# Hybrid attention and pooling layer on eight cores: five more weight slots for the first kind of core, and its second batch of weights read after the first values are turned

### What does this kernel compute?

```python
h = rms_norm(x, norm_gain)
proj = jnp.einsum('bsd,de->bse', h, w_in)                 # (B, S, 16384)
q, k, v, z_attn, u_pool, z_pool, gates = jnp.split(proj, splits, axis=-1)
q, k = rms_norm(q per head), rms_norm(k per head)
for g, (window, dilation) in enumerate(((128, 1), (512, 4), (2048, 16))):
    o_g, lse_g = dilated_window_attention(partial_rope(q[:, :, g]), partial_rope(k[:, :, g]), v[:, :, g],
                                          window, dilation)
attn = sum(softmax(lses) * outs)
y_attn = (attn * silu(z_attn)) @ w_branch_attn
pool = concat((causal_mean(u_g, 2**(g+1)) - u_g) @ pool_maps[g]) * pool_scale
y_pool = (pool * silu(z_pool)) @ w_branch_pool
x = x + (sigmoid(g1) * y_attn + sigmoid(g2) * y_pool) @ w_out
```

### Which lines change?

Only for the first kind: five weight slots are added, in the bytes of the x buffers xs3 to xs7. Blocks with index 8 to 95 use these five and slots 0 to 2 in turn, instead of slots 0 to 7. Block 8 waits until all of x is scaled, and block 9, with all that follow it, until the values of head 0 of dilations 1 and 4 have been turned by DMA. In STEPS the last pieces of the values of the first two groups (index 1 and 4) now come ahead of those of the other blocks. For all kinds the model of the DMA queues gets another rate for turning DMAs, which the build uses to order instructions.

```diff
--- before.py
+++ after.py
@@ -28,7 +28,7 @@
 NCST = 124
 
 
-STEPS = [[i] for i in range(8)] + [[0, 1, 2], [3, 4, 5], [6, 7], [0, 1, 2]]
+STEPS = [[i] for i in range(8)] + [[0, 1, 2], [3, 4, 5], [6, 7], [1], [4]]
 
 
 class Buf:
@@ -316,17 +316,19 @@
 
     def ring_add(self, eng, p, size):
         self.ring_move()
-        self.rings[eng].append([size, p])
+        turn = self.TURN[eng] if size > 0 else (424.0, 0.06)
+        self.rings[eng].append([abs(size), p, turn])
         self.ring_plan()
 
     def ring_move(self):
         busy = [e for e, q in self.rings.items() if q]
-        for e in busy:
-            self.rings[e][0][0] -= (self.t - self.ring_t) * self.rate(e, busy)
+        rates = [(e, self.rate(e, busy)) for e in busy]
+        for e, r in rates:
+            self.rings[e][0][0] -= (self.t - self.ring_t) * r
         self.ring_t = self.t
 
     def rate(self, e, busy):
-        return 16 * self.TURN[e][0] / sum(self.TURN[k][1] for k in busy)
+        return 16 * self.rings[e][0][2][0] / sum(self.rings[k][0][2][1] for k in busy)
 
     def ring_plan(self):
         self.ring_n += 1
@@ -630,6 +632,10 @@
         wsl += [wt[:, 2048 * i:2048 * i + 2048].rearrange("p (k n) -> p k n", n=128) for i in range(8)]
     for i in range(len(wsl)):
         B_w.append(S.buf(f"w{i}", OW + 4096 * i, OW + 4096 * (i + 1)))
+    if not NH:
+        for i in range(8, 13):
+            wt, b, _ = one(f"w{i}", com.lo[f"xs{i - 5}"][1], [128, KC, 128], BF16)
+            wsl.append(wt), B_w.append(b)
     X = OW + 8 * 4096
 
     NXS, NKST, NVST = 8, 6, 7 if HL == 128 else 6
@@ -818,7 +824,7 @@
 
     W = [dict(ev=Ev()) for _ in WO]
     E_x = {(c, j): Ev() for c in range(NCH) for j in range(8)}
-    NFIRST = 16 if NH else 0
+    NFIRST = 16 if NH else 96
     wtake = [0]
 
     def loader():
@@ -826,11 +832,21 @@
         for k, key in enumerate(WO):
             if k == NFIRST:
                 pos = 0
-            if k >= NFIRST:
+            if NH:
+                pos %= 8 if k >= NFIRST else 16
+            elif 8 <= k < NFIRST:
+                pos = (8, 9, 10, 11, 12, 0, 1, 2)[k % 8]
+            else:
                 pos %= 8
             yield ("acq", P_w[pos])
             first = []
             at_c = {0: (0, 2), 1: (0, 5), 4: (1, 0), 6: (2, 0)} if NH else {0: (0, 2), 1: (0, 5), 7: (1, 4)}
+            if not NH and k == 8:
+                yield ("wait", E_sc)
+            if not NH and k == 9:
+                for ev in E_turn:
+                    yield ("wait", ev)
+                first = [B_v0[0], B_v1[0]]
             if k in at_c:
                 yield ("wait", E_x[at_c[k]])
                 first = [B_xs[xpos[at_c[k]]]]
@@ -1292,7 +1308,7 @@
                         drop(w)
 
 
-    E_tabb = [Ev(), Ev()]
+    E_tabb, E_turn = [Ev(), Ev()], [Ev(), Ev()]
     E_pad0, E_pad = Ev(), Ev()
     E_hk, E_hv = [Ev() for _ in range(NHEAD)], [Ev() for _ in range(NHEAD)]
     E_k2a, E_v2a = [Ev() for _ in range(NHEAD)], [Ev() for _ in range(NHEAD)]
@@ -1361,7 +1377,7 @@
         F.fire(E_hk[h])
 
     def load_v(h, i):
-        yield ("dma", "sp", 524e3, lambda s: s.dma_start_transpose(
+        yield ("dma", "sp", -524e3, lambda s: s.dma_start_transpose(
             out=v2[i][:, 0:16, :], in_=v2d[h]), [B_v2d[(h, c)] for c in HALO], [B_v2[i]], f"lv{i}", 4.8)
         F.fire(E_hv[h])
 
@@ -1461,10 +1477,12 @@
         t0 = 16 if g == 2 and NH else 0
         V["vi"], V["vs"], V["B_v"] = vi, vt, B_v
         yield ("wait", e)
-        yield ("dma", "sp", 300e3, lambda s: s.dma_start_transpose(
+        yield ("dma", "sp", -300e3, lambda s: s.dma_start_transpose(
             out=vt[:, t0:t0 + tiles, :], in_=vT[ti][:, 0:128 * tiles]), [B_vT[ti]], [B_v], f"tv{g}{vi}", 4.8)
         F.release(P_vT, ti)
         F.fire(V["ev"])
+        if h == 0 and g < 2:
+            F.fire(E_turn[g])
 
     def queries(g, h, Q):
         w = yield from take("b", BQ + 8 * g + h)
```

### Where does the old version spend its time?

One profiled execution on the slowest core, in us unless ns is written; L12 is line 12 of the kernel. 1 busy time (PEld: TensorE's weight loads), 2 busy tenths in 40 slices (PEclk: granted clock), 3 DMA queues, 4 the chain that ended last, 5 costly groups with the idle time before them and its releaser, 6 DMA issues.

```text
span 1481.3 us, 24419 instructions; the slowest of 8 cores (1464.7 to 1481.3 us)
## 1 busy us (share of the span) xinstructions
PE 1425.9 (96%) x8806; PEld 841.8 (57%) x8806; DVE 653.6 (44%) x1025; ACT 487.0 (33%) x935; POOL 96.5 (7%) x174
## 2 busy tenths in 40 slices
PE   3796999999999999999999999999999999999997
PEld 1364666556665665655656555555555555555554
DVE  5675665465565555655546574321212121212221
ACT  4643554444545455453554221111111111110000
POOL 1210000000000000000000000000000000000000
PEclk9998999999999999999999999999999999999999
DMA  9739344443343434434444334343433434346963
GB/s 232 196 58 114 59 69 72 68 81 66 57 70 66 83 67 68 72 67 68 67 81 75 64 64 81 58 71 58 72 66 64 70 59 72 58 70 146 222 176 112
DMA packets 80991, 127.36 MB, mean 86 GB/s; under 512 B 44512, under 2 KB 52704, under 8 KB 80864
## 3 DMA queue, kind: packets, MB, share of 16 engines
q0 software_dynamic: 23184, 84.42, 34.7%
q1 hardware_dynamic: 57104, 39.46, 10.5%
q10 hardware_dynamic: 576, 1.82, 0.4%
HBM read 190.30 MB, written 9.83 MB: 135 GB/s over the span
## 4 chain that ended last, share of the span: by engine, by line
PE 90%; DMA 5%; DVE 2%; issue 1%; ACT 1%; SPq 0%; POOL 0%; DVEq 0%; ACTq 0%; POOLq 0%
PE ps L1132 65%; PE ps L2027 9%; PE ps L1962 9%; PE ps L1660 3%; DMA s_av<-s_avT 2%; PE ps L1685 2%; PE ps L1182 1%; DMA s_aw<-wst 1%; DMA s_xs<-xc 1%; PE ps L1688 1%; DMA s_axt<-xc 1%; PE ps L1870 1%; DVE s_aqS L1196 0%; DVE s_aqS L1214 0%; DVE s_aqS L1216 0%
## 5 line engine op out<-in xcount | busy, mean ns | idle before, releaser
L1132 PE MATMUL ps<-s_ahO,s_aw 128*128 128x512 bf16 (+3 forms) x6144 | 1099.8, 334 | 35.7 <-ACT s_asqf L949 22.5
L1132 PEld LDWEIGHTS ps<-s_ahO,s_aw 128*128 128x128 bf16 x6144 | 602.0, 98 | 463.7 <-issue 46.6
L1922 DVE SCALAR_TENSOR_TENSOR s_atg<-s_atg,ps 128x512 f32<-128x512 f32 (+2 forms) x96 | 54.7, 570 | 302.3 <-PE ps L1962 302.3
L845 POOL DMA_DIRECT2D s_aw<-wst x160 | 85.1, 533 | 1283.3 <-PE ps L1132 1009.5
L1911 ACT ACTIVATE s_atg<-ps,s_halfb 128x512 f32<-128x512 f32 (+2 forms) x96 | 57.0, 594 | 325.0 <-PE ps L1132 325.0
L1196 DVE SCALAR_TENSOR_TENSOR s_aqS<-ps,s_cst,s_arr 128x512 bf16<-128x512 f32 (+2 forms) x72 | 58.7, 816 | 186.4 <-ACT s_arr L1194 184.7
L2027 PE MATMUL ps<-s_amT,s_aw 128*128 128x512 bf16 (+2 forms) x768 | 130.1, 333 | 0.0
L1179 ACT ACTIVATE s_asq<-ps 128x512 bf16<-128x512 f32 (+2 forms) x144 | 71.4, 497 | 113.1 <-PE ps L1132 112.6
L2027 PEld LDWEIGHTS ps<-s_amT,s_aw 128*128 128x128 bf16 x768 | 75.1, 98 | 54.8
L1190 ACT ACTIVATE s_arr<-ps 128x512 f32<-128x512 f32 (+2 forms) x144 | 72.4, 503 | 96.1 <-PE ps L1182 77.4
L1194 ACT ACTIVATE s_arr<-s_arr 128x512 f32<-128x512 f32 (+2 forms) x144 | 77.2, 536 | 13.3 <-ACT s_arr L1190 0.4
(11 more groups left out here) (88 smaller groups left out, 812.3 us busy)
## 6 DMA issues: line engine op xcount, KB each, us to landing
s_aw<-wst POOLq DMA_DIRECT2D x160, 512.0 KB, 5.5
s_xs<-xc SPq DMA_DIRECT2D x8, 512.0 KB, 9.9
s_axr<-xc SPq DMA_DIRECT2D x16, 256.0 KB, 5.3
out<-s_aob SPq DMA_DIRECT2D x16, 256.0 KB, 3.1
s_axt<-xc SPq DMA_DIRECT2D x8, 352.0 KB, 10.5
s_axr<-xc SPq DMA_DIRECT2D x16, 176.0 KB, 4.3
out<-s_aob SPq DMA_DIRECT2D x16, 176.0 KB, 2.9
s_xs<-xc SPq DMA_DIRECT2D x8, 336.0 KB, 12.2
```

The lines of the kernel that those rows point to most:

```text
L845: yield ("dma", "pool", 1048e3, lambda g: g.dma_start(out=t[:].rearrange("p k n -> p (k n)"), in_=src), first, bufs, dsem)
L1132: yield ("op", "pe", mm_us(n), lambda t, kc=kc, a=lhs(kc), b=rhs(kc): t.matmul(ps[i][:, 0:n], lhsT=a, rhs=b, start=(kc == 0), stop=(kc == ...
```

### What were the times without the change?

| | |
|---|---|
| time, median of 3 runs (lowest to highest) | 1505.58 us (1482.21 to 1657.72) |
| the profiled execution: its own time, and the span of its slowest core | 1482.92 us, 1481.3 us |
| spans of the cores | 1464.7 to 1481.3 us |
| PE busy on core 0 | 1425.9 us (96%), granted clock 0.992 |
| chain of waits on core 0 | PE 90%, DMA 5% (of it the turning of values 2%, weights 1%) |
| a weight block, issue to landing, median | 5.5 us in the whole span, 12.0 us from 95 to 135 us |
| DMA engines busy from 99 to 121 us, core 0 | nearly all of the time |

### Did it help?

The edit saved 0.53% of the run time.

The kernel takes 1476.05 us (median of 20 runs) against 1487.82 us (median of 20 runs of the kernel before). The ratio is 0.9947, with a 95% interval of 0.9923 to 0.9972: about 8 us faster, a difference that is clear but under 2%. The medians are over all runs, but disturbed runs, in which a die was granted a lower clock or the time lies over 1.5% above the kernel's fastest, are left out of every ratio, and where too few others were left no ratio is given.

What follows compares the result with a forecast made beforehand. Core 0, ending last, was taken as bound by TensorE with one hole in the changed stretch; cores 3 and 6 would then set the end. 1481.3 - 1474.8 = 6.5 us, so 1482.9 becomes about 1476.5; forecast 1477 us, range 1469 to 1503.

Steps and rivals of the forecast that it cites:

- the wait of TensorE: Core 0, behind the dilation-16 values: 11.28 us idle until 130.41 us, as slow turns kept both vT buffers in use.
- one remedy: Cores 0 and 4: turns start about 2 to 4 us earlier, with only one weight block loading beside them.
- that sum: Core 0: turns end near 108 us, gate's weights land at 114 to 120, so 1481.3 falls to about 1471 us.
- Two turns: Core 0, first two turning DMAs: started 2 to 4 us earlier, at roughly the 7.2 us median, they end near 108 us.
- 9 to 11.3 us of the hole: Core 0, TensorE's 11.28 us wait behind the dilation-16 values: this much of it was to go.
- that floor: Cores 3 and 6, with no such hole to lose, stay at 1474.6 and 1474.8 us and set the end; 6.5 us gained.
- The way to slower: Cores 2, 3, 6 and 7: new order opens holes of some 15 us, kernel takes 1490 us; slower by over 2%: 0.05.
- a few us either way: The other two kinds of core: changed DMA rates in the scheduler may reorder them, by a few us faster or slower.

Runs made afterwards that it cites:

- run 7: Not a label of a run: the words come from "TensorE had run 7 us at a granted clock of 0.61", a length of time on core 0 before the change.
- the first experiments: The split by core against the kernel before: the change on cores 0 and 4 alone, ratio 0.9957; the new order on the other six cores alone, ratio 0.9982.

### Why was the prediction right?

The main cause: the gain is the removal of one hole, 11.28 us on core 0 and 11.39 us on core 4, in which TensorE stood idle on the two cores that ended last in the profile before. With the change on these two cores alone the ratio to the time before was 0.9957 (0.9922 to 0.9991), and with the change in the other six cores' order of instructions alone 0.9982 (0.9962 to 1.0003), with the hole still there (10.0 us on core 0); the whole change gave 0.9947 (0.9923 to 0.9972).

- What the hole was. The forecast read the wait of TensorE, put down to the copy of values into their buffer vT, back to the DMAs that turn (transpose) the values and still held both vT buffers, and from there to the eight weight loads beside them. That held. With the weight loads held back by the wait alone, a first turn issued at the same moment took 7.2 instead of 30.3 us, and the hole was gone. With the wait taken out of the changed kernel, and the order on every engine kept, the first two turns took 22 us instead of 4. In the kernel before the profile counts 1466 packets of the turns (0.37 MB) and 1181 of the weights (4.31 MB) from 98 to 126 us on core 0: some five of the one for four of the other, though one of the weights holds some 14 times as much. The Trainium skill, "DMA: Bandwidth & Descriptors", section "Queues, rings and completion order", says that each DMA engine takes turns between its queues packet by packet; a turn made of small packets beside a load made of large ones would then last about as long as the loads do. The runs agree: the first turn took 4.0 us with next to no load beside it, and it ended 2.1 to 2.4 us behind the last of the eight loads in the three kernels in which it met the burst (129.5 and 127.1 us before, where a ninth load, asked for at 119.7 us, landed later; 119.5 and 117.3 with the wait taken out; 120.8 and 118.7 with the five slots alone).

- Which part removes it. The forecast took the parts as one remedy, earlier turns with few loads beside them. The runs show that each part is enough alone, by a different way: the wait keeps the loads off the turns (cores 0 and 4 at 1469.3 and 1469.6 us), the order of the last pieces sends the turns out before the loads (1469.9 and 1467.0 us), and the five slots send the loads out 6 us earlier, so that the burst and the slow turn in it end in time (1470.9 and 1468.3 us, ratio 0.9945). All three together gave 1470.9 and 1470.5. Their gains don't add, since there is one hole to remove. The whole change also puts the first products of attention ahead of the gate's on TensorE; that isn't needed, since the five slots alone leave that order as it was and the hole shrank to 0.5 us.

- The sizes on core 0. The forecast said about 1471 us for core 0 and 1468 for core 4; they took 1470.9 and 1470.5. That core 0 came out so closely is in part luck, since three terms of that sum were off. Two turns, 2 to 4 us earlier than before and at the median of 7.2 us, were to end near 108 us; they started 4.4 and 7.1 us earlier, took 4.0 and 3.6 us, and the next load went out at 101.5 us. The median is one of turns with a load beside them: in the profile after, each of the 21 turns of core 0 from 156 us on has one. Then 9 to 11.3 us of the hole were to go; idle time fell by 11.28 - 2.5 = 8.8 us, because three waits of attention took the hole's place. And the clock was left out: behind the hole TensorE had run 7 us at a granted clock of 0.61, which by our estimate costs 7.0 x (1 - 0.61) = 2.7 us. Of these 8.8 + 2.7 = 11.5 us 10.4 reached the end of core 0; where the last 1.1 us went was not followed.

- Who sets the end then. The forecast took 6.5 us off, because cores 3 and 6 stood at 1474.6 and 1474.8 us in the one profile before. Measured is 1482.9 x 0.0053 = 7.9 us. The direction and the size hold, but the size by luck, for that floor is not there: in 29 executions of the kernel before, timed beside the first experiments, the medians of cores 3 and 6 are 1467.7 and 1466.8 us, and those of cores 0 and 4 both 1481.3. In the 20 executions after the change cores 0 and 4 have medians of 1471.0 and 1471.2 us, the others 1461.7 to 1467.2. So cores 0 and 4 gained some 10 us, and they still end last in nine of the 20; core 1 or 5 does in eight (before, in nine of the 29), and there the end does not wait for cores 0 and 4. In the profile after, core 5 ended last, at 1477.2 us. It waits for its rotation table behind turns and loads on its own queues: the two halves of the table took 24.9 and 24.8 us to land there, against 12.9 and 8.6 us on core 1, which runs the same program. That isn't the new order: with the order of before, core 5 took 1487.2 us beside the five slots alone and 1456.7 beside the change on cores 0 and 4 alone. Why one of two equal cores is caught, and in some executions only, stays open.

- The way to slower, holes of some 15 us from the new order on cores 2, 3, 6 and 7, did not come: with that order alone they took 1462.2 to 1469.4 us. Over more executions their medians were 1466.8 to 1468.7 us before (29 executions), 1462.8 to 1467.4 with that order alone (12) and 1461.7 to 1462.1 after the whole change (20): none to some 5 us shorter, as the forecast's "a few us either way" allowed.

### What carries over to other kernels?

A wait that the profile puts down to a copy can be a DMA two steps back that holds the copy's buffer; look at what else the DMA queues carried while it was under way. A DMA of small packets that lies on the critical path should go out ahead of a burst of bulk loads, or the burst should wait for it or end earlier; here one of these was enough, and the others then brought nothing more. When the slowest two of eight cores get faster, look for the core that ends last then in more than one execution: the one profile before named cores 3 and 6 here, and it is mostly core 0, 4, 1 or 5.

### What did the runs show of the hardware?

- Turning the first values, tiles of 128 x 1280 and 128 x 1536 in bf16, by DMA took 3.6 to 4.0 us on core 0 from issue to landing with next to no weight load beside it, 7.2 us with one load of 512 KB, and 15.5 to 32.6 us in a burst of eight such loads or in its tail. The forecast set the 30 us against the median of 7.2, a stretch of four times; against a turn with no load beside it it is eight times.
- A hole of TensorE cost more than its length here: behind 11.28 us of idle time on core 0 the granted clock was 0.61 over 7 us, by our estimate 2.7 us on top; behind 11.39 us on core 4 it was 0.75 over 7 us, 1.8 us on top.
